# Eight-core hybrid encoder block: order of the first loads, the mixers' last slots and the last group's norms

**Profile.** How to read it: one execution, slowest core, us unless ns; L and a number is a source line. 1 busy time by engine, 2 the same in 40 slices (tenths; PEclk the granted TensorE clock), 3 DMA queues, 4 the chain that set the end, 5 groups by cost and what they waited for, 6 DMA issues and landing times.

```text
span 2348.9 us, 36447 instructions; the slowest of 8 cores (2317.5 to 2348.9 us)
## 1 busy us (share of the span) xinstructions
PE 2098.3 (89%) x12241; PEld 1034.7 (44%) x12464; DVE 1032.1 (44%) x1470; ACT 824.4 (35%) x1352; POOL 681.6 (29%) x681
## 2 busy tenths in 40 slices
PE   4788797688879777999999999999999999999697
PEld 2344444355545543444444444444444444444243
DVE  3567777445865533314423423423423423422423
ACT  3466886133445351313213212312322322321212
POOL 3442334753574133104203203202302302302103
PEclk9899998999989988999999999999999999999899
DMA  6637897578877656645844754755664665654351
GB/s 187 198 108 210 199 209 165 132 142 159 157 149 161 141 167 227 194 161 144 232 181 162 215 198 161 198 196 164 194 217 144 195 217 162 182 200 161 108 179 54
DMA packets 155973, 406.92 MB, mean 173 GB/s; under 512 B 77072, under 2 KB 101648, under 8 KB 126992
## 3 DMA queue, kind: packets, MB, share of 16 engines
q1 hardware_dynamic: 82000, 350.55, 44.7%
q0 software_dynamic: 6208, 37.23, 10.9%
q10 hardware_dynamic: 67584, 16.79, 4.6%
HBM read 370.44 MB, written 67.11 MB: 186 GB/s over the span
## 4 chain that ended last, share of the span: by engine, by line
PE 75%; DMA 7%; issue 6%; DVE 4%; ACT 4%; POOL 3%; SPq 1%; DVEq 0%; ACTq 0%; POOLq 0%
PE bank L1093 19%; PE bank L1105 19%; PE bank L1119 5%; PE bank L1129 4%; PE bank L1059 4%; PE bank L1054 4%; PE bank L852 4%; PE bank L942 3%; DMA s_cs<-cs_keep 3%; PE bank L928 3%; PE bank L1067 2%; PE bank L907 2%; PE bank L862 2%; PE bank L881 1%; DVE s_bz L1415 1%
## 5 line engine op out<-in xcount | busy, mean ns | idle before, releaser
L1093 PE MATMUL bank<-s_cT,s_slot 128*128 128x512 bf16 x2006 | 443.2, 380 | 21.4 <-DMA s_cT<-s_cn 19.2
L1105 PE MATMUL bank<-s_slot,s_uT 128*128 128x512 bf16 x2007 | 441.0, 379 | 2.2
L1093 PEld LDWEIGHTS bank<-s_cT,s_slot 128*128 128x128 bf16 x2048 | 200.9, 98 | 262.4 <-issue 22.5
L1105 PEld LDWEIGHTS bank<-s_slot,s_uT 128*128 128x128 bf16 x2048 | 200.4, 98 | 241.6
L785 POOL TENSOR_SCALAR s_stat<-s_stat 128x1 f32<-128x1 f32 x96 | 28.7, 299 | 942.7 <-ACT s_junk L1304 939.4
L1588 DVE TENSOR_TENSOR s_uT<-s_sg 128x512 bf16<-128x512 f32 x256 | 177.3, 692 | 275.2 <-ACT s_sg L1333 275.2
L1304 ACT ACTIVATE s_junk<-s_hh 128x1024 bf16<-128x1024 f32 x96 | 101.3, 1055 | 550.0 <-DVE s_hh L1566 518.1
L1566 DVE TENSOR_TENSOR s_hh<-bank,s_hh 128x512 f32<-128x512 f32 x128 | 88.1, 690 | 424.6 <-PE bank L1105 384.0
L1333 ACT ACTIVATE s_sg<-bank 128x512 f32<-128x512 f32 x256 | 152.9, 597 | 313.8 <-PE bank L1093 312.1
L708 POOL TENSOR_TENSOR s_AB<-s_t 128x512 bf16<-128x512 f32 x96 | 169.8, 1791 | 170.6 <-DVE s_t L1473 133.4
L928 PE MATMUL bank<-s_aT,s_wdl 128*128 128x512 bf16 x723 | 181.0, 395 | 23.2 <-DVE s_t L1473 14.9
(11 more groups left out here) (102 smaller groups left out, 2517.5 us busy)
## 6 DMA issues: line engine op xcount, KB each, us to landing
s_slot<-wSb SPq DMA_DIRECT2D x192, 1024.0 KB, 6.0
wSb<-wS POOLq DMA_DIRECT2D x24, 1024.0 KB, 12.6
s_cs<-cs_keep SPq DMA_DIRECT2D x48, 512.0 KB, 6.0
s_xb<-x SPq DMA_DIRECT2D x32, 512.0 KB, 4.1
s_hh<-x SPq DMA_DIRECT2D x8, 2048.0 KB, 20.2
out<-s_hh SPq DMA_DIRECT2D x32, 512.0 KB, 9.6
s_bias<-rpbx SPq DMA_DIRECT2D x8, 1472.0 KB, 10.5
aT_keep<-s_aT SPq DMA_DIRECT2D x8, 1024.0 KB, 6.2
```

The lines of the kernel that those rows point to most:

```text
L1093: m = e.matmul(bk[:, :], lhsT=wu[:, fc % 4, kc, :], rhs=cT[:, kc, :], start=(kc == 0), stop=(kc == 7))
L1105: m = e.matmul(bks[tt][:, :], lhsT=uT[:, fc, tt * 128:(tt + 1) * 128], rhs=wd[:, k, :], start=(fc == 0), stop=(fc == 31))
```

**Old kernel.**

| what | value |
| --- | --- |
| time, median of 3 runs (lowest to highest) | 2359.72 us (2344.62 to 2518.36) |
| time of the profiled execution | 2349.96 us |
| its span on the slowest core (all cores) | 2348.9 us (2317.5 to 2348.9) |
| PE busy (share of the span) | 2098.3 us (89%) |
| chain that ended last: PE, DMA, issue | 75%, 7%, 6% |
| PE busy in 1000 to 1020 us, granted clock | 19.89 of 20 us (93 matmuls), 1.00 |
| PE busy in 860 to 870, 870 to 880, 880 to 900 us | 3.50, 9.91, 7.67 us |
| granted clock in the same three stretches | 0.50, 0.93, 0.68 |
| PE busy in 2180 to 2200 us, granted clock | 1.05 of 20 us, 0.61 |
| granted clock in 2200 to 2220, 2300 to 2320, 2320 to 2349 us | 0.88, 0.93, 0.85 |
| POOL addition that writes mxT (L800), 64 of them | 1658 ns each |
| DMA busy share in 0 to 10, 10 to 20, 20 to 30 us | 0.76, 0.83, 0.66 |

**Task.**

```python
a = rms_norm(x, g_mix)
qa, ka, va, qd, kd, vd, gate_na, gate_dil = split(a @ w_in)     # w_in: 1024 x 5888
y_na = merge(neighborhood_attention(heads(qa, 8), heads(ka, 8), heads(va, 8), rpb))
y_dil = merge(dilated_attention(rotary(heads(qd, 12)), rotary(heads(kd, 12)), heads(vd, 12)))
mixed = sigmoid(gate_na) * (y_na @ w_branch_na) + sigmoid(gate_dil) * (y_dil @ w_branch_dil)
h = x + mixed @ w_out
c = rms_norm(h, g_mlp)
h = h + square(relu(c @ w_up)) @ w_down                         # 1024 x 4096, 4096 x 1024
e = rms_norm(h, g_ple)
h = h + sigmoid(e @ w_ple_gate) * (p @ w_ple_proj)
return rms_norm(h, g_final)
```

**Patch.**

- In the mixers' first slots the first q and k weights are requested after two tiles' norms instead of at once, and V's weights after the fifth; within a slot, V's products come first and those of k and q one step later; V is stored and loaded one slot later, so that the queue need not wait for a store just issued.
- In the mixers' last slots ten gate products (chunks 0 to 4, both gates) run instead of eight, from slot 51; four weight slots instead of two are loaded ahead of them. The tokens (aTg) and the mixers' outputs (yg) of the first group are requested ahead of the other weights; x of the second group is requested later. For this the buffers are laid out anew.
- The last group's MLP norms are computed in the ple of the group ahead and transposed into mxT. Its second half of down goes tile by tile, its ple norms are computed and transposed at once after each tile, and its ple sums are DVE's instead of POOL's.

```diff
--- before.py
+++ after.py
@@ -32,7 +32,8 @@
 NSLOT = 7
 NG = 8
 ENGINES = ("pe", "act", "dve", "pool", "sp")
-FILL = {52: (1,), 53: (0, 1), 54: (0, 1), 55: (0, 1), 56: (0,)}
+FILL = {51: (1,), 52: (0, 1), 53: (0, 1), 54: (0, 1), 55: (0, 1), 56: (0,)}
+N_EARLY = 5
 
 
 class Sem:
...
@@ -333,29 +334,30 @@
                 acc = [sb(phd, f"acc{i}", [128, SEQ], F32) for i in range(2)]
         bias = [bias0, bias1]
 
-        late = [sb(es, f"slot{i}", [128, 4096], BF16) for i in range(2, NSLOT)]
+        late = [sb(es, f"slot{i}", [128, 4096], BF16) for i in range(4, NSLOT)]
         hh = [sb(es, "hh0", [128, 4, D], F32)]
         aTg = sb(es, "aTg", [128, 8, 512], BF16)
+        yg = sb(es, "yg", [128, 6, 512], BF16)
+        wPP = sb(es, "wPP", [128, 2, 1024], BF16)
+        pT = [sb(es, f"pT{i}", [128, 2, 512], BF16) for i in range(2)]
+        junk2 = sb(es, "junk2", [128, D], BF16)
 
         hh.append(sb(es, "hh1", [128, 4, D], F32))
 
-        slots = [sb(es, f"slot{i}", [128, 4096], BF16) for i in range(2)] + late
+        slots = [sb(es, f"slot{i}", [128, 4096], BF16) for i in range(4)] + late
         wA = sb(es, "wA", [128, 4, 1024], BF16)
         wB = sb(es, "wB", [128, 2, 1024], BF16)
+
         with ExitStack() as g0:
             sg0 = sb(g0, "early", [128, 16, 512], F32)
         uT = sb(es, "uT", [128, 32, 512], BF16)
-        wPP = sb(es, "wPP", [128, 2, 1024], BF16)
 
         grow = sb(es, "grow", [128, 3, D], F32)
+        cT = sb(es, "cT", [128, 8, 512], BF16)
         mxT = sb(es, "mxT", [128, 8, 512], BF16)
-        cT = sb(es, "cT", [128, 8, 512], BF16)
-        yg = sb(es, "yg", [128, 6, 512], BF16)
-        pT = [sb(es, f"pT{i}", [128, 2, 512], BF16) for i in range(2)]
         cn = [sb(es, f"cn{i}", [128, D], BF16) for i in range(3)]
         sg = [sb(es, f"sg{i}", [128, 512], F32) for i in range(4)]
         mm_ = [sb(es, f"mm{i}", [128, 512], F32) for i in range(4)]
-        junk2 = sb(es, "junk2", [128, D], BF16)
         stat = sb(es, "stat", [128, 3 * NT], F32)
 
 
@@ -521,7 +523,13 @@
             e.dma_start(out=cst[:], in_=cst_d[:, :]).then_inc(const_in.up(("const",), by=16), 16)
             for m in range(N_NA + NLAG + 1):
                 if 2 <= m < 10:
-                    load_v(m - 2)
+                    keep_v(m - 2)
+                if m == 9:
+                    load_bias(1, 0)
+                if 3 <= m < 11:
+                    load_v(m - 3)
+                if m == 9:
+                    load_bias(1, 1)
                 if m == 10:
                     load_v(8)
                 if 10 <= m <= N_NA:
@@ -533,13 +541,8 @@
                     load_bias(0, m)
                 if m == 3:
                     e.dma_start(out=dmask[:], in_=dmask_d[:, :]).then_inc(dmask_in.up(("dmask",), by=16), 16)
-                if m == 8:
-                    load_bias(1, 0)
-                    load_bias(1, 1)
-                if 1 <= m < 9:
-                    keep_v(m - 1)
-                if m in (9, 13):
-                    load_pos((m - 9) // 4)
+                if m in (10, 13):
+                    load_pos((m - 10) // 3)
                 if 10 <= m < 32 and m % 3 == 2:
                     keep_aT((m - 11) // 3)
                 if 18 <= m < 22:
@@ -595,14 +598,15 @@
                     for part in range(2):
                         for half in range(2):
                             w.wait_ge("qkd", N_DIL // 8 - 1, part, half)
-                    load_slot(0)
-                    load_slot(1)
+                    for l in range(4):
+                        load_slot(l)
                 if dc == N_DIL + DLAG - 2:
                     w.wait_ge("dprojV", N_DIL - 1)
                     w.wait_ge("g0_end")
-                    load_slot(2)
-                    load_slot(3)
                     load_a(0)
+                    for k in range(40, 42):
+                        w.wait_ge("free", "yst", "dil", k)
+                    load_y(0)
                     load_slot(4)
                     load_slot(5)
                     load_x(0)
@@ -611,9 +615,7 @@
                 w.wait_ge("end", 3, en)
             for dc in range(N_DIL - 2, N_DIL):
                 w.wait_ge("free", "yst", "dil", dc)
-            load_y(0)
             e.dma_start(out=grow[:], in_=grows_d[1:4, :].partition_broadcast(128)).then_inc(grow_in.up(("grow",), by=16), 16)
-            load_x(1)
             for l in range(7, len(order)):
                 load_slot(l)
                 part, g, i, _ = order[l - NSLOT]
@@ -622,7 +624,7 @@
                     load_y(g + 1)
                 if (part, i) == ("G", 2) and g >= 2:
                     store_out(g - 2)
-                if (part, i) == ("U", 1) and 1 <= g and g + 1 < NG:
+                if (part, i) == ("U", 1) and g + 1 < NG:
                     load_x(g + 1)
             store_out(NG - 2)
             store_out(NG - 1)
@@ -633,7 +635,6 @@
             e = nc.gpsimd
             w = Waiter(e, at)
             e.memset(mhalf[:], -0.5).then_inc(pool_done.up(("mhalf",)), 1)
-            e.dma_start(out=wqk[0][:], in_=wN_d[0].rearrange("p (k n) -> p k n", k=8)).then_inc(wqk_in[0].up(("wqk", 0), by=16), 16)
             for i in range(2):
                 e.memset(vst[i][:, :, :, 64:128], 1.0).then_inc(pool_done.up(("vst_ones", i)), 1)
 
@@ -723,6 +724,8 @@
             for t in range(6):
                 norm_rstd(t)
                 if t == 1:
+                    e.dma_start(out=wqk[0][:], in_=wN_d[0].rearrange("p (k n) -> p k n", k=8)).then_inc(wqk_in[0].up(("wqk", 0), by=16), 16)
+                if t == 4:
                     e.dma_start(out=wv[:], in_=wNV_d.rearrange("p (k n) -> p k n", k=8)).then_inc(wv_in.up(("wv",), by=16), 16)
             for m in range(N_NA + NLAG + 1):
                 for i in range(4):
@@ -769,8 +772,10 @@
                             w.wait_ge("qkd", N_DIL // 8 - 1, part, half)
                     e.dma_start(out=wA[:], in_=wA_d.rearrange("p (k n) -> p k n", k=4)).then_inc(wpost_in[0].up(("wA",), by=16), 16)
                     e.dma_start(out=wB[:], in_=wB_d.rearrange("p (k n) -> p k n", k=2)).then_inc(wpost_in[1].up(("wB",), by=16), 16)
-                if dc == N_DIL + 7:
-                    w.wait_ge("att_end", N_DIL // 8 - 2)
+                if dc == N_DIL + DLAG:
+                    w.wait_ge("dprojV", N_DIL - 1)
+                    w.wait_ge("g0_end")
+                    w.wait_ge("aT_kept", NG - 1)
                     e.dma_start(out=wPP[:], in_=wPP_d.rearrange("p (k n) -> p k n", k=2)).then_inc(wpost_in[2].up(("wPP",), by=16), 16)
                 if dc >= DLAG + 2 and unit(dc - DLAG - 2)[2] == 0:
                     _, _, _, n = unit(dc - DLAG - 2)
@@ -816,7 +821,7 @@
                     for tt in range(4):
                         rstd("c", 0, g + 1, tt)
                 for tt in range(4):
-                    for hf in range(2):
+                    for hf in range(2 if g < NG - 1 else 0):
                         w.wait_ge("mm_p", g, tt, hf)
                         hs = hh[g % 2][:, tt, hf * 512:(hf + 1) * 512]
                         e.tensor_tensor(out=hs, in0=hs, in1=mm_[mmr.held("p", g, tt, hf)][:], op=ALU.add).then_inc(
@@ -998,10 +1003,10 @@
                 return slots[l % NSLOT][:, :].rearrange(pattern, **k), l
 
             def early_gate(c, part):
-                wg, l = slot("G", 0, part, "p (o k j) -> p o k j", o=4, k=8)
+                wg, l = slot("G", 0, 2 * (c // 4) + part, "p (o k j) -> p o k j", o=4, k=8)
                 bk = banks[PJ + pj.take(w, "g0", c, part)]
                 for kc in range(8):
-                    m = e.matmul(bk[:, :], lhsT=wg[:, c, kc, :], rhs=aT[:, kc, 0:512], start=(kc == 0), stop=(kc == 7))
+                    m = e.matmul(bk[:, :], lhsT=wg[:, c % 4, kc, :], rhs=aT[:, kc, 0:512], start=(kc == 0), stop=(kc == 7))
                 m.then_inc(pe_done.up(("g0", c, part), ("slot_read", l), ("g0_end",)), 1)
 
             for t in range(4):
@@ -1011,13 +1016,12 @@
                     s_ = 4 * (m - NLAG) + i
                     if 0 <= s_ < 4 * N_NA:
                         na_scores(s_)
-                    if m < 8:
-                        if i < 2:
-                            proj("kq"[i], m, 2)
-                    elif m < N_NA:
+                    if 8 <= m < N_NA:
                         proj("kkqq"[i], m, i % 2)
                     if 1 <= m < 9:
                         proj_v(m - 1, i)
+                    if m < 8 and i in (1, 2):
+                        proj("kq"[i - 1], m, 2)
                     if m < 7:
                         transpose_norm(4 * (m + 1) + i)
                     if m >= N_NA and i < 2:
@@ -1073,7 +1077,7 @@
                 m.then_inc(pe_done.up(("brdl", g, c), ("gates_end", g)), 1)
 
             def first_gates():
-                for c in range(4, 8):
+                for c in range(N_EARLY, 8):
                     gate(0, c)
                 for c in range(8):
                     branches(0, c)
```

(79 more changed lines are left out.)

**Effect.** Run time went down by 0.58%.

The changed kernel took 2338.32 us (median), the kernel before 2351.04 us in the same comparison; the ratio of the times is 0.9942, 95% interval 0.9923 to 0.9961. That is 13.6 us less (0.0058 x 2351), where 48 us were forecast. In some executions of each kernel the cores of one die have a lower granted clock and need longer; the ratios leave those executions out, the two medians hold them. The profiled execution took 2340.39 us; its cores need 2293.9 to 2339.3 us.

A forecast was written before the change was run, and what follows sets the result against it. The prediction took three stretches to be limited by the matmul engine's waits, not its work: last group about 27 us, mixers to gates about 16, start 5, summing to 48 us off about 2352, so 2304 us, range 2286 to 2330.

The forecast's parts named there:

- The start: First slots: two tiles come ahead of the weights, V covers part of the transposed wait, V's store frees x; 5 us gain.
- transposed tiles: Start: 13.0 us of matmul engine waits for transposed tiles, part of which V's products were to cover.
- normalised tiles: Start: 21.8 us of matmul engine waits for normalised tiles, to shrink as two tiles come ahead of the weights.
- V's later stores and loads: Start: the store of V no longer holds up the loads of x; part of the 5 us gain.
- From mixers to groups: Stretch from mixers to gates: 20.3 us of waits saved, some 3 to 5 us back as a wait; gain about 16 us.
- two waits, for the tokens and for the mixers' outputs: From mixers to gates: waits of 8.0 and 12.3 us, saved by requesting tokens first and outputs next.
- The two gate products moved into the mixers' last slots: Mixers' last slots: the two further products are the same work done earlier.
- The last group: Last group: waits for transposed norms and gate projection vanish, some clock time returns, the tail shortens; together about 27 us.
- The wait of the gate projection: Last group: 4.4 us goes, as each tile's chain hides behind the next tile's 32 products (6.9 us).
- the tail: End of the last group: sums moved from POOL to DVE shorten it by about 1 us.
- the gap ahead of the first up product: Last group's first products: the 19.2 us wait for transposed norms should vanish, as norms run during the group ahead.
- the 2.5 us that a lower clock behind the gap was to give back: Last group: about 12 products that ran at half clock after the 19.2 us wait give back 2.5 us.

The follow-up runs named there:

- the first four experiments: Edits of the changed kernel: whole start put back (0.9883); only first slots' order (0.9836); only V's stores/loads, second bias table, positions (0.9932); last group's transposes issued earlier (2330.2 us).

**Why the prediction of 2304 us was wrong.**

**The main cause.** The change gained 0.6% instead of the forecast 2%, above all because the new order of the first eight slots makes the matmul engine wait for its own results. V's products come first and those of k and q one step later, but the copies that empty the banks of k and q (a bank holds the sums of a product until it is copied out) were moved by two steps. They now stand behind work on scores that the matmul engine issues after the products: the copy of q behind the exponential on the scalar engine, the copy of k behind the bias on the vector engine. The bank ring has two entries, so V's next product waits for those copies: 24.6 us in all between 60 and 200 us, 3.6 us before. With only this order put back, copies included, the kernel took 0.984 of the time before (0.978 to 0.989) against 0.994 (0.992 to 0.996) for the whole change; with the order kept and only the two copies moved ahead of the bias and the exponential it took 0.986 (0.982 to 0.991); the order with its late copies, put alone into the kernel before, made the neighbourhood mixer end 8.3 us later. So it is the place of the copies that costs, not the order of the products. Other waits went, so all waits of the matmul engine in this stretch together grew only from 25.4 to 32.8 us; they are 25.9 us with the order put back and 24.1 us with the copies moved (medians of the cores). The clock does not account for it: the granted clock from 60 to 200 us was 0.92 before and 0.945 both with the change and with the copies moved (medians of the cores).

The Trainium skill, "PSUM — Partial Sum Buffer", section "Engine vs sequencer instructions", says that the scalar and vector engines work their queues strictly in order. The trace agrees: q's product ended at 129.2 us, its copy began at 133.2 us, behind an exponential that began at 132.3 us. The Trainium skill, "Perfetto Trace Analysis", section "Optimizing Tensor Performance", advises independent products to rotate through banks, so that emptying one overlaps the next product; here two banks rotate, and that left 24.6 us of waits with the late copies and 9.1 us with the early ones.

**The start: forecast 5 us faster, measured 9.3 us slower** at the end of the neighbourhood mixer (426.1 to 435.4 us; here and below, times at which products start are medians of the eight cores). The prediction counted waits that would shrink. For transposed tiles that was right: k and q's wait for them fell from 8.2 to 0.5 us between 60 and 200 us, and V began 8.5 us earlier. For normalised tiles it was wrong: that wait grew from 21.8 to 30.8 us on the core that the prediction read (medians of the cores 23.4 and 27.6 us). But the step that failed is another: the prediction put the new order itself at no cost and did not ask who empties the banks in it. The diff shows it without any run: the products of k and q move one step, their copies two, behind the bias and the exponential of that later step. This term missed by 14 us.

**V's later stores and loads: counted as a gain, and by the marks they are one.** One load of V now waits 9.9 us, and this looked like a second loss. With the old schedule of stores and loads put back that wait went, and the mixer ended 8.1 us later still. The time does not show it (0.993 of the time before, against 0.994), so the size of this gain is not shown. A wait that stands out in the list isn't the loss by its own length.

**From mixers to groups: forecast 16 us, measured 8.4 us** (from the last q and k projection of the dilated mixer to the first up product, 167.2 to 158.8 us; 5.6 us if the stretch is taken on each core by itself, 163.9 to 158.3). The forecast took two waits, for the tokens and for the mixers' outputs, at 20.3 us, less 3 to 5 us that the branches would wait instead. Both waits did go, but 20.3 us was the value of one core; the median of the eight is 16.0 us. What came in their place is 5.7 us of waiting for the vector engine at the branches and 1.6 us (4.3 us on the core shown) of waiting for the weights of an early gate product, which the sum of the forecast did not have. The two gate products moved into the mixers' last slots are no loss over the stretch: the slots grew by 5.3 us (66.0 to 71.3), with 3.6 us more of matmul work in them and 2.4 us less behind them. These shares are read from waits and were not tried one by one.

**The last group: forecast 27 us, measured 19.4 us** (168.1 to 148.7 us from the last gate product ahead of it to the end). The mechanism was right and a size was off. The wait of the gate projection (4.4 us) went, and the tail from the end of the last product to the end is 2.2 us shorter (12.5 to 10.3). But the gap ahead of the first up product, forecast to vanish, is 8.0 us (19.6 before), and the 2.5 us that a lower clock behind the gap was to give back did not come: 11 products of the core shown ran at the granted clock of 0.50, the lower level of 1.2 GHz, behind the gap before, 12 do now. The prediction took it that norms made earlier are transposed earlier and that the transposes cost nothing by themselves. The fourth norm is ready at 2158.4 us on the core shown, but its transpose is issued at 2163.2 us, behind the last sigmoids of the embedding stage, and 7.3 us pass from there to the first product. The landing takes 7.1 to 8.8 us on the eight cores, 3.0 to 3.5 us before the change, when no loads ran just ahead of the transposes. Issuing transposes earlier, in a way that made the scalar engine stand still ahead of its sigmoids, brought the last one forward by only 1.1 us, and the gap grew to 12.8 us. So whether an earlier issue would close the gap, and whether the weight loads beside it slow the transpose, stays open.

**The sum.** By the starts of products on the median core the change gains 21.4 us: 9.3 lost, 8.4 and 19.4 gained, and 2.9 us within stretches that it hardly touches; the longest of these scatters from 348 to 360 us over eight kernels, so 2.9 us says nothing. The time is that of the slowest core, and gained 13.6 us. In the runs compared the slowest core lies 15.4 us over the median core before the change (means of 15 runs: 2352.4 and 2337.0 us) and 17.6 us with it (15 runs: 2334.6 and 2317.0 us), which is 2.2 of the 7.8 us between the two gains. The 15 runs before the change stem from the comparison with the first four experiments, where that kernel took 2353 us on average; beside the changed kernel it took about 2349 us (2335.6 / 0.9942), and that is another 4 us. Neither is explained.

**What to carry to other kernels.**

When products change places, follow the bank of each to the copy that empties it, and see what stands ahead of that copy in its engine's stream: a copy behind work that depends on products still to be issued turns a full ring into a round trip through two engines (4.8 us from q's product to V's in the place shown, 3.7 us of them idle). Put a copy that frees a bank ahead of the work on newer results. And count what a moved load or norm reaches last (here the landing of the fourth transpose, 7.3 us behind its issue at the end of the stage), not when its first part is ready. Read a wait on all cores before it goes into a sum: 20.3 us on one core was 16.0 us in the median.

**What the runs showed of the hardware that was not expected.**

The transpose of a tile of 128x1024 bf16 from on-chip memory to on-chip memory, four for the norms of the last group, took 3.0 to 3.5 us from issue to landing before the change, 3.0 to 8.8 us with it, and 3.0 to 17.2 us in the run where they were issued in another rhythm (all eight cores). The cores of one execution differ by more than most parts of this change are worth: 2293.9 to 2339.3 us, with mean granted clocks from 0.976 down to 0.963; the slowest core is another one from run to run.
